# Up products 34 tiles ahead of the gates, activations and down tiles moved between two rings, two staging buffers of gates

## The diff under test

Up tiles now run up to 34 (`FIRST_UP`) ahead of the down tiles, where they ran 18: three per two beats up to beat 14, then one per five beats, and none in the first 16 tile beats. The activations of the first 16 tiles lie in `ring`, so the first 12 down tiles are loaded into the slots of `xT`, and the next ones move into `ring` as its activations are used up. `ring` no longer serves as staging; two staging buffers are left.

```diff
-STAGES = 4
+IN_RING = 16
+FIRST_UP = IN_RING + RUN_AHEAD
+V_IN_UP = 12
+STAGES = 2
 def u_until(beat):
+    if beat <= QUADS_AT:
+        return max(0, beat) * 3 // 2
     if beat <= TILES_AT:
-        return max(0, min(RUN_AHEAD, beat))
-    return min(TILES, RUN_AHEAD + beat - TILES_AT)
+        return min(FIRST_UP, QUADS_AT * 3 // 2 + (beat - QUADS_AT) // 5)
+    return min(TILES, max(FIRST_UP, RUN_AHEAD + beat - TILES_AT))
...
+        def v_place(j):
+            if j < V_IN_UP:
+                return u_raw[:, j % U_RING, :]
+            return k.ring[:, j - V_IN_UP if j < V_IN_UP + 3 else (j - V_IN_UP - 3) % V_RING, :]
         def act_of(j):
-            at = j % ACTS
+            if j < IN_RING:
+                return ring_acts[:, j, :]
+            at = (j - IN_RING) % ACTS
...
         def spread_of(g):
-            at = stage_of(g)
-            return halves[:, at, :, :] if at < 2 else ring_halves[:, at - 2, :, :]
+            return halves[:, stage_of(g), :, :]
...
             def load_u(j):
-                if j >= U_RING:
+                if FIRST_UP <= j < FIRST_UP + U_RING:
+                    sp.wait_ge(s["v_done"], max(v for v in range(V_IN_UP) if v % U_RING == j % U_RING) + 1)
+                elif j >= U_RING:
                     sp.wait_ge(s["u_done"], j - U_RING + 1)
...
             def load_v(j):
-                if j >= V_RING:
+                if j < V_RING:
+                    sp.wait_ge(s["u_done"], max(u for u in range(FIRST_UP) if u % U_RING == j % U_RING) + 1)
+                elif V_IN_UP + 2 <= j <= V_IN_UP + 6:
+                    sp.wait_ge(s["v_done"], j - 2)
+                else:
                     sp.wait_ge(s["v_done"], j - V_RING + 1)
-                else:
-                    sp.wait_ge(stored[2 + j // 2], 16 * (GROUPS // STAGES))
...
-            for j in range(RUN_AHEAD + U_RING - 1):
+            for j in range(FIRST_UP):
                 load_u(j)
...
-                if RUN_AHEAD + U_RING - 1 + j < TILES:
+                if FIRST_UP <= RUN_AHEAD + U_RING - 1 + j < TILES:
                     load_u(RUN_AHEAD + U_RING - 1 + j)
...
-                if j >= ACTS:
+                if j >= IN_RING + ACTS:
                     act.wait_ge(s["v_done"], j - ACTS + 1)
```

More of the change, by code:

```diff
@@ L1843, in experts @@
     with stage(nc, "dve_done", "shifted", "exps", "indexed", "chosen", "turned", "kept", "hot1", "hot2", "hot1_act", "spread", "copied",
-               "stored0", "stored1", "stored2", "stored3", "u_done", "gelus_u", "gated", "v_done", "dots", "gelus", "early_gelus", "early_coefs", "diagonals", "coefs", "summed", "early_in", "y_added",
+               "stored0", "stored1", "u_done", "gelus_u", "gated", "v_done", "dots", "gelus", "early_gelus", "early_coefs", "diagonals", "coefs", "summed", "early_in", "y_added",
                "g_in0", "g_in1", *[f"u_in{n}" for n in range(U_RING)], *[f"v_in{n}" for n in range(V_RING)]) as (block, s):
@@ L1851, in experts @@
         halves = p.staging[:, :].rearrange("p (g j t) -> p g j t", g=2, j=P)
-        ring_halves = k.ring[:, :, :].rearrange("p u c -> p (u c)").rearrange("p (g j t) -> p g j t", g=2, j=P)
         near = p.staging[:, :].rearrange("p (e g j t) -> p e g j t", e=2, g=GROUPS, j=READ)
@@ L1855, in experts @@
         more_acts = k.wide[:, SPARSE:TT, :].rearrange("p a c -> p (a c)").rearrange("p (n t) -> p n t", t=DENSE)
+        ring_acts = k.ring[:, :, :].rearrange("p u c -> p (u c)").rearrange("p (n t) -> p n t", t=DENSE)
+        def v_place(j):
+            if j < V_IN_UP:
+                return u_raw[:, j % U_RING, :]
+            return k.ring[:, j - V_IN_UP if j < V_IN_UP + 3 else (j - V_IN_UP - 3) % V_RING, :]
         def act_of(j):
-            at = j % ACTS
+            if j < IN_RING:
+                return ring_acts[:, j, :]
+            at = (j - IN_RING) % ACTS
             return own_acts[:, at, :] if at < OWN_ACTS else more_acts[:, at - OWN_ACTS, :]
@@ L1866, in spread_of @@
         def spread_of(g):
-            at = stage_of(g)
-            return halves[:, at, :, :] if at < 2 else ring_halves[:, at - 2, :, :]
+            return halves[:, stage_of(g), :, :]
         bank_of, bank_before = {}, {}
         for j in range(TILES):
-            bank_of[j] = j % 2 if j < RUN_AHEAD else j % 4
+            bank_of[j] = j % 2 if j < FIRST_UP else j % 4
             bank_before[j] = max([i for i in range(j) if bank_of[i] == bank_of[j]], default=None)
@@ L1884, in load_v @@
             def load_v(j):
-                if j >= V_RING:
+                if j < V_RING:
[3 more added lines that the diff above has]
+                else:
                     sp.wait_ge(s["v_done"], j - V_RING + 1)
-                else:
-                    sp.wait_ge(stored[2 + j // 2], 16 * (GROUPS // STAGES))
-                sp.dma_start(k.ring[:, j % V_RING, :], A["peer_uv"][bass.ds((l * TILES + j) * P, P), DM:2 * DM]).then_inc(v_in[j % V_RING], 16)
+                sp.dma_start(v_place(j), A["peer_uv"][bass.ds((l * TILES + j) * P, P), DM:2 * DM]).then_inc(v_in[j % V_RING], 16)
             def load_gates(c):
@@ L1991, in with_v @@
                         last = nc.tensor.matmul(k.bank[4 + 2 * t + half][:, :], act_of(j)[:, t * P:(t + 1) * P],
-                                                k.ring[:, j % V_RING, half * 512:(half + 1) * 512], start=j == 0, stop=j == TILES - 1)
+                                                v_place(j)[:, half * 512:(half + 1) * 512], start=j == 0, stop=j == TILES - 1)
                 last.then_inc(s["v_done"], 1)
```

## What the kernel has to compute

```python
def peer_ffn(x, wq, keys, u, v):            # u, v: 16384 experts x 1024, float32
    ...
    top, pos = lax.top_k(cand, PEER_TOPK)
    eidx = jnp.take_along_axis(cidx, pos, axis=-1)
    gate = jax.nn.softmax(top, axis=-1)
    ...
    def chunk(args):
        xb, ib, gb = args
        act = jax.nn.gelu(jnp.einsum('td,tkd->tk', xb, u[ib]))
        return jnp.einsum('tk,tkd->td', gb * act, v[ib])
```

## Baseline

| | before |
|---|---|
| median of 3 runs | 3734.75 us (3728.69 to 3737.64) |
| profiled execution | 3733.43 us, span 3731.7 us |
| mean granted PE clock | 0.92 |
| PE busy | 3226.0 us (86%) |
| DVE busy | 2438.7 us (65%) |
| ACT busy | 806.8 us (22%) |
| DMA moved | 943.36 MB, mean 253 GB/s |
| gathers of rows (software queue) | 536.90 MB, 35.4% of the DMA engines |
| stores and loads of gates, 512-byte packets | 33.56 MB, 3.0% of the DMA engines |
| down tiles, PE matmuls (both sources) | 927.6 us |
| up tiles, PE matmuls | 941.1 us |

### One profiled run, no edit

The page is one execution under the profiler, slowest core; times in us unless marked ns, Lnnn a source line. Parts: engine busy times, 40 slices in busy tenths (PEclk is TensorE's granted clock), DMA queues, the critical chain, the costliest instruction groups (busy, mean ns, idle before and its releaser), DMA issues. The chain is left out here.

```text
span 3731.7 us, 40363 instructions
## 1 busy us (share of the span) xinstructions
PE 3226.0 (86%) x13452; PEld 2273.4 (61%) x13452; DVE 2438.7 (65%) x5250; ACT 806.8 (22%) x2020; POOL 881.9 (24%) x856
## 2 busy tenths in 40 slices
PE   7959888598799999999688589795987999999995
PEld 6737676475466666666266467674754666666662
DVE  4665546888676665666646564469886766666666
ACT  2332312146200000000033333221562000000000
POOL 0012203237322222222100232031462222222221
PEclk9969878799899999999889798797998999999997
DMA  3100113369999999999731010123799999999997
GB/s 117 46 1 1 63 33 104 115 211 383 355 412 417 417 416 415 415 416 403 314 101 40 1 37 36 52 79 137 240 389 346 411 416 417 416 417 415 415 402 292
DMA packets 235346, 943.36 MB, mean 253 GB/s; under 512 B 19584, under 2 KB 85632, under 8 KB 164864
## 3 DMA queue, kind: packets, MB, share of 16 engines
q0 software_dynamic: 73728, 536.90, 35.4%
q1 hardware_dynamic: 95360, 370.31, 26.1%
q10 hardware_dynamic: 66048, 33.56, 3.0%
HBM read 904.52 MB, written 35.65 MB: 252 GB/s over the span
## 5 line engine op out<-in xcount | busy, mean ns | idle before, releaser
L1971 PE MATMUL bank<-peer_x_late,xT 128*128 128x256 f32 x4096 | 941.1, 384 | 95.3 <-ACT peer_acts_u L2037 49.9
L1971 PEld LDWEIGHTS bank<-peer_x_late,xT 128*128 128x128 f32 x4096 | 788.8, 193 | 305.9 <-issue 154.8
L2099 DVE CUSTOM_DVE_ANT_0 peer_slots<-peer_slots,wide 128x1024 f32<-128x1024 f32 x512 | 628.5, 1227 | 513.4 <-DMA peer_slots<-in_peer_uv,peer_rows 510.7
L1919 POOL DMA_INDIRECT peer_slots<-in_peer_uv,peer_rows x512 | 519.4, 1015 | 1469.9 <-DVE h L2110 1330.7
L1991 PE MATMUL bank<-ring,peer_acts_u 128*128 128x512 f32 x1280 | 580.9, 598 | 62.9 <-DVE peer_acts_u L2130 62.9
L2110 DVE SCALAR_TENSOR_TENSOR h<-peer_slots,peer_coef,h 128x1024 f32<-128x1024 f32 x416 | 533.6, 1283 | 8.0 <-DVE peer_coef L2107 0.6
L1991 PEld LDWEIGHTS bank<-ring,peer_acts_u 128*128 128x128 f32 x1280 | 245.2, 192 | 316.0 <-issue 307.5
L1991 PE MATMUL bank<-ring,wide 128*128 128x512 f32 x768 | 346.7, 597 | 5.7 <-DMA ring<-in_peer_uv 5.7
L1991 PEld LDWEIGHTS bank<-ring,wide 128*128 128x128 f32 x768 | 147.0, 192 | 158.1 <-issue 146.0
L2037 ACT ACTIVATE peer_acts_u<-bank 128x256 f32<-128x256 f32 x160 | 60.1, 380 | 645.9 <-PE bank L1971 639.6
L2091 DVE TENSOR_TENSOR peer_hot<-iota,peer_picks 128x512 f32<-128x512 f32 x256 | 167.5, 700 | 41.6 <-PE bank L1960 29.4
(11 more groups left out here) (465 smaller groups left out, 4199.2 us busy)
## 6 DMA issues: line engine op xcount, KB each, us to landing
xT<-in_peer_ut SPq DMA_DIRECT2D x256, 512.0 KB
ring<-in_peer_uv SPq DMA_DIRECT2D x256, 512.0 KB
peer_staging<-gates SPq DMA_DIRECT2D x32, 1024.0 KB, 17.2
ring<-in_w_in SPq DMA_DIRECT2D x48, 512.0 KB, 3.6
ring<-in_peer_wq SPq DMA_DIRECT2D x32, 512.0 KB, 3.6
gates<-ring ACTq DMA_DIRECT2D x16, 1024.0 KB
gates<-peer_staging ACTq DMA_DIRECT2D x16, 1024.0 KB
nsa_w<-in_cmp_w SPq DMA_DIRECT2D x2, 4096.0 KB, 12.2
```

The lines of the kernel that those rows point to most:

```text
L1919: nc.gpsimd.indirect_dma_start(out=p.slots[:, n % ROW_SLOTS, :], out_offset=None, in_=A["peer_uv"], in_offset=bass.IndirectOffsetOnAxis(ap ...
L1971: last = nc.tensor.matmul(k.bank[bank_of[j]][:, 0:DENSE], u_raw[:, j % U_RING, b * P:(b + 1) * P], p.x_late[:, b, :], start=b == 0, stop=b ...
L2099: nc.vector.tensor_tensor_reduce(out=u, in0=u, in1=k.wide[:, t, :], scale=1.0, scalar=0.0, op0=ALU.mult, op1=ALU.add, accum_out=p.dots[:, ...
```

## Timing with the edit

The edit cost 2.0% of the run time.

The changed kernel takes 3807.53 us (median of 4 runs, 3804.19 to 3810.97) for 3735.15 us before: ratio 1.0198, 95% interval 1.0184 to 1.0211. It is 72 us slower, 36 us per layer. Bytes and busy times are nearly the same (943.36 MB moved, DVE 2436.9 us busy for 2438.7, PE 3253.4 us for 3226.0), so most of the time is in waits, not in work.

A forecast was written before the change was run, and what follows sets the result against it. It took PE (749 of 758 us busy) and full DMA engines at 410 GB/s to bound the tile beats together. Per layer 14 + 12 + 8 - 20 - 5 = +9 us, about +20 us over two layers: 3755 us, range 3700 to 3820.

The forecast's parts named there:

- the saving of 20 us per layer in the tile beats: First 16 tile beats, without up tiles: paced by their bytes, 5.6 us each for 6.89, saving 20 us.
- the forecast of +9 us: Per layer, all costs and savings summed: 14 + 12 + 8 - 20 - 5 = +9 us, slower.
- Fourteen microseconds for a later first quad: Before the first quad: 18 up tiles done instead of 12, about two fitting an earlier PE wait; 14 us later.
- twelve for PE's extra work in the quads: Quad stretch, PE busy 159 of 178 us: nine more up tiles ask 31 us of PE, 12 us beyond the stretch.
- a DMA share of 0.94 there: Quad stretch before the change: DMA share 0.94, stated beside PE's busy time; no cost in us was given for it.
- Eight microseconds for two staging buffers: Quads, a group lasting 11 us: with two buffers for four, copies sometimes wait for a store; 8 us lost per layer.
- Five microseconds from the handover: Handover from quads to down tiles, 35 us: first down tiles' loads no longer wait for the last stores; 5 us saved.

## Looking back

### Why the prediction was wrong

Forecast were 3755 us and a chance of 0.55 of slower; measured were 3807.53 us. The direction was right, the size was not: +20 us forecast, +72 us measured. It fell inside the range of 3700 to 3820 us.

The step that failed is the saving of 20 us per layer in the tile beats: from the first down product to the layer's last addition the time fell by 0.6 us (858.8 us for 859.4). Up to the first down product the sum came nearer: 14 + 12 + 8 - 5 = 29 us later by the forecast, 37 us by the trace. Of the 27 us per layer by which the forecast of +9 us missed, 19 are the saving and 8 lie ahead of the first down product. That the part ahead came near is luck, as the points below show: two of its terms price causes that set little, and the bytes moved there have no term.

The main cause of the 72 us is what the change put ahead of the first down product: that product came 37 us later in layer one (1034.3 for 997.2 us) and 39 us later in layer two, counted from its first up product, and nothing of it was won back behind. Two limits meet there: the transfers, at a DMA share of 1.03 from 880 us on, and the stores of the gates, which everything waits for and which have half their buffers. Part of the 37 us is assigned by runs. With an even pace of up tiles (one per beat up to the first quad and five per 16 beats behind it, for three per two and one per five) and an eighth of the 16 extra tiles' products, cutting those tiles' loads to an eighth as well brought the first down product 19 us forward in layer one (1013.2 for 1032.1 us), 12 us in layer two, and the program 27 us. The even pace alone made the program 14 us faster. The remaining 18 to 22 us per layer over the kernel before, 32 us of the program, are in a kernel that still has the two staging buffers and the new order of loads; no run divides them.

Point by point:

- *Twenty microseconds saved in the tile beats, since 16 beats go at the pace of their bytes, 5.6 us for 6.89.* This is the step that failed. The 16 beats gained 12 us (96.4 for 108.8), and the beats behind them lost 13. The 16 beats took 6.0 us each and not 5.6: DVE, which has the choosing of a token block in 12 of them, was busy 86 of 96 us, and PE waited 28.0 us for its gating. The forecast also took the mean rate of all tile beats, 410 GB/s, for these first ones, which ran at 379 before the change and at 314 after it. In them only 30.3 MB were moved, for 41.2 MB before; the queue of tiles and gates moved 7.9 MB less, as it should without 16 up tiles, but the gathers of rows 3.0 MB less too, and these had to be made behind. There the DMA engines were already full (share 1.02 before, 1.01 after), so the next 94 beats took 13 us more, for 276.4 MB instead of 272.0 MB; at 413 GB/s the 4.4 MB are 11 us. With the choosing of one token block left out, the 16 beats fell from 96.4 to 82.8 us and the program by 25 us, but the kernel before gained 14 us of the same cut. So DVE is a part only: from the first down product to the last up product the two kernels without that choosing take 749.0 us (changed) and 757.7 us (before) in layer one, 752.6 and 757.8 in layer two, a gain of 9 and 5 us; with the choosing it is 766.1 for 765.8, and 763.5 for 765.2. Even with DVE relieved, 11 to 15 of the 20 us stay away.

The bytes of the two stretches, before and then after (the page of queues, 997 to 1106 us and 1034 to 1131 us; q0 are the gathers of rows, q1 the up and down tiles and gates):

```profile
DMA packets 7820, 41.23 MB, mean 379 GB/s; under 512 B 859, under 2 KB 859, under 8 KB 4724
...
q0 software_dynamic: 3257, 23.80, 53.8%
q1 hardware_dynamic: 4556, 17.34, 41.1%
```

```profile
DMA packets 5239, 30.27 MB, mean 314 GB/s; under 512 B 575, under 2 KB 575, under 8 KB 2516
...
q0 software_dynamic: 2848, 20.83, 56.9%
q1 hardware_dynamic: 2389, 9.41, 27.6%
```

- *Fourteen microseconds for a later first quad, twelve for PE's extra work in the quads.* Both are plain in the trace, and neither sets the end. The first quad came 26 us later and not 14, as 21 up products stood ahead of it for 14 before, where the forecast had 18 and 12; PE was busy 248 of 262 us. With 48 us of PE's work per layer taken out (the products of 16 up tiles cut to an eighth) the program took 3801.7 us; with the first quad back at its old time, 3793.9 us; with both, 3793.3 us; the first down product stayed within 1032 to 1035 us in all. The later first quad and the pace of up tiles gave back 14 us of the program; PE's work 6 us in one pair of kernels and 1 us in the other, whose spreads overlap. Its busy time fell by 35 us only, at a lower granted clock (0.92 for 0.97), but PE then waited 40 us for ACT's activations of the quads, for 12 in the changed kernel, so it was not PE that set the pace. The terms summed to 26 us per layer for causes that, taken away together, give back about 7 (14 us over two layers).

- *No term for the bytes moved into the quads.* The prediction wrote down a DMA share of 0.94 there and used it only for PE's sum. The 8.4 MB of 16 up tiles were taken out of the tile beats' sum and never added where they went: without 7.3 MB of them the first down product came 19 us earlier in layer one and 12 in layer two, with PE's products cut too. This missing term and the 26 us above, of which 7 came back, err in opposite ways and nearly cancel.

- *Eight microseconds for two staging buffers.* In the kernel before, two buffers instead of four cost the program 6 us, 3 per layer (ratio 1.0017, 95% interval 1.0002 to 1.0033). The quads' end came 17 us later there, and the handover from there to the first down product was 18 us shorter (18 for 36). In the changed kernel ACT waited 20.7 us for stores and the handover was 32 us; what the buffers cost there was not measured, as no kernel had the rest of the change with four.

- *Five microseconds from the handover.* The time from the end of the quads to the first down product was 4 us shorter (31.7 for 35.9), but not for the reason given. The first down tiles no longer wait for stores, but for up products, so their loads start at 996 us and are still beside the last store (1003.5 to 1028.8 us); in the kernel before they started at 955.7 us and were beside it too (962.5 to 991.7 us). That store took 25 us in the changed kernel and 29 us before. In the kernel before with two staging buffers it took 5.6 us in layer one, with its down tiles loaded long before and the gathers of rows nearly at rest, but 18 us in layer two. With the first gates' load put ahead of the down tiles' it took 18.5 us, but the first down product then waited for its tile and came at 1042.0 us; the program took 3783.9 to 3815.1 us. So a handover without these loads beside the store was not shown to be shorter. The loads of the first down tiles and of the gates, which are issued when the last store has landed (timeline of SP; kernel before, changed kernel, kernel before with two staging buffers):

```profile
955.71 17.53 SPq L1889 DMA_DIRECT2D ring<-in_peer_uv  x4
991.72 0.81 SPq L1894 DMA_DIRECT2D peer_staging<-gates  x2
```

```profile
996.00 18.73 SPq L1906 DMA_DIRECT2D xT<-in_peer_uv  x4
1028.77 0.81 SPq L1911 DMA_DIRECT2D peer_staging<-gates  x2
```

```profile
984.51 0.91 SPq L1892 DMA_DIRECT2D peer_staging<-gates  x2
```

The Trainium skill, page "DMA: Bandwidth & Descriptors", section "Queues, rings and completion order", says that each DMA engine goes round the queues that have work, one packet at a time. The traces agree in kind: a store of 1 MB in 512-byte pieces landed in 5.6 us when little else was moved (0.11 MB of gathers), and in 25 us beside 7.2 MB of gathers and 1.6 MB of down tiles. No run here shows the packets' order itself.

What stays open is how the 18 to 22 us per layer that are left with the loads, the pace and the products relieved divide between the staging buffers, ACT's waits for them and the handover. One profiled execution per kernel doesn't carry differences of a few microseconds: two traces with nothing different ahead of the first down product differ by up to 5 us there.

### What to carry to other kernels

Work that runs ahead takes its bytes along. Where DMA engines are near full on both sides of a move, the sum must have the bytes as a term at both places; here the move gained nothing. A busy engine beside them was freed of 35 us of busy time and moved the end by no more than 2. When one engine's work leaves a stretch, price the stretch by the next limit of each kind, DVE too, not just by bytes. And a buffer taken away is cheap or dear by what else is queued at the moment when its last transfer must land.

### What the runs showed of the hardware that was not expected

The latency of one and the same 1 MB store reached from 5.6 us to 29 us with what else was moved beside it. In the 5.6 us the DMA engines moved 1.22 MB, 218 GB/s; in the slow cases they ran near 390 GB/s, mostly for other transfers. And a stretch's full DMA share hides a debt: 13 us were added to 94 beats with unchanged work, with PE busy 0.99 and 0.98 of them, beside 4.4 MB more to move, most of it gathers that the beats ahead had left over.
